# GpSimd in place of VectorE for the post-norm scaling at the joints of a four-FFN decoder trunk

**Profiler page.** One profiled execution on the slowest core, in us unless ns is written; L12 is line 12 of the kernel. 1 busy time (PEld: TensorE's weight loads), 2 busy tenths in 40 slices (PEclk: granted clock), 3 DMA queues, 4 the chain that ended last, 5 costly groups with the idle time before them and its releaser, 6 DMA issues.

```text
span 1428.4 us, 29450 instructions
## 1 busy us (share of the span) xinstructions
PE 1412.2 (99%) x11003; PEld 1346.2 (94%) x11003; DVE 889.8 (62%) x1480; ACT 742.7 (52%) x1218; POOL 161.9 (11%) x229
## 2 busy tenths in 40 slices
PE   9999999999999999999999999999999999999998
PEld 9999999999888999999999999999877699999998
DVE  6655535999888675554376555349755548655534
ACT  6555424788646565553265555346533346555423
POOL 0111000010110011110011111001144201111000
PEclk9999999999999999999999999999999999999999
DMA  6444443344242254444434444444599643444441
GB/s 242 163 149 151 153 154 136 119 152 146 100 155 98 89 177 147 147 147 148 147 119 166 154 151 147 154 147 150 187 293 285 212 156 118 169 152 150 147 147 67
DMA packets 50776, 221.01 MB, mean 155 GB/s; under 512 B 6705, under 2 KB 23474, under 8 KB 28802
## 3 DMA queue, kind: packets, MB, share of 16 engines
q1 hardware_dynamic: 38882, 189.07, 38.0%
q0 software_dynamic: 6192, 24.64, 5.2%
q10 hardware_dynamic: 5616, 6.16, 1.3%
HBM read 213.07 MB, written 6.77 MB: 154 GB/s over the span
## 4 chain that ended last, share of the span: by engine, by line
PE 94%; DVE 3%; ACT 2%; issue 1%; DMA 0%; DVEq 0%
PE psum L283 16%; PE psum L287 15%; PE psum L282 15%; PE psum L381 8%; PE psum L380 8%; PE psum L382 8%; PE psum L2681 2%; PE psum L2639 2%; PE psum L309 1%; PE psum L300 1%; PE psum L325 1%; PE psum L304 1%; PE psum L2510 1%; PE psum L311 1%; PE psum L315 1%; PE psum L1553 1%
## 5 line engine op out<-in xcount | busy, mean ns | idle before, releaser
L270 DVE TENSOR_TENSOR w_lo<-raw,w_hi 128x2048 fp32r<-128x2048 f32 x159 | 368.6, 2318 | 290.5 <-ACT w_hi L263 290.4
L263 ACT ACTIVATE w_hi<-raw 128x2048 fp32r<-128x2048 f32 x155 | 296.7, 1914 | 351.7 <-PE psum L382 207.8
L282 PE MATMUL psum<-h_hi,w_hi 128*128 128x320 f32 x1504 | 446.0, 310 | 0.0
L283 PE MATMUL psum<-h_lo,w_hi 128*128 128x320 f32 x1504 | 444.1, 309 | 0.0
L282 PEld LDWEIGHTS psum<-h_hi,w_hi 128*128 128x128 f32 x1504 | 282.1, 188 | 2.6 <-issue 1.3
L283 PEld LDWEIGHTS psum<-h_lo,w_hi 128*128 128x128 f32 x1504 | 283.4, 188 | 0.5
L287 PE MATMUL psum<-h_hi,w_lo 128*128 128x320 f32 x1504 | 251.3, 309 | 0.0
L287 PEld LDWEIGHTS psum<-h_hi,w_lo 128*128 128x128 f32 x1504 | 228.3, 188 | 0.3 <-DVE w_lo L270 0.3
L380 PE MATMUL psum<-hid_hi,w_hi 128*128 (+1 forms) x704 | 217.4, 309 | 0.0
L381 PE MATMUL psum<-hid_lo,w_hi 128*128 (+1 forms) x704 | 217.4, 309 | 0.0
L382 PE MATMUL psum<-hid_hi,w_lo 128*128 (+1 forms) x704 | 217.4, 309 | 0.0
(11 more groups left out here) (459 smaller groups left out, 1957.4 us busy)
## 6 DMA issues: line engine op xcount, KB each, us to landing
raw<-wts SPq DMA_DIRECT2D x161, 1024.0 KB, 4.8
h_plain<-cache_t POOLq DMA_DIRECT2D x44, 160.0 KB, 3.7
h_plain<-cache_t SPq DMA_DIRECT2D x44, 160.0 KB, 3.7
arena<-s POOLq DMA_DIRECT2D x4, 1024.0 KB, 7.2
sgs<-arena POOLq DMA_DIRECT2D x4, 1024.0 KB, 4.6
marena<-cache_t POOLq DMA_DIRECT2D x20, 160.0 KB, 4.0
marena<-cache_t SPq DMA_DIRECT2D x20, 160.0 KB, 3.6
raw<-cache_c SPq DMA_DIRECT2D x16, 128.0 KB, 4.2
```

The source lines that it names most:

```text
L263: act.activation(w_hi[c0 % 2][:, :], raw_of(c0, pair)[:, :], ACT.Copy).then_inc(hi_ready, 1)
L270: eng.tensor_tensor(w_lo[c0 % 2][:, :], raw_of(c0, pair)[:, :], w_hi[c0 % 2][:, :].bitcast(F32), ALU.subtract).then_inc(lo_ready, 1)
L282: pe.matmul(outs[n], wtile(w_hi, c0, tile0 + n * K + k), src_hi(k), start=(k == 0), stop=False)
L283: pe.matmul(outs[n], wtile(w_hi, c0, tile0 + n * K + k), src_lo(k), start=False, stop=False)
```

**Old kernel.**

| what | value |
|---|---|
| time, median of 3 runs | 1430.1 us (1429.97 to 1430.61) |
| span of the profiled execution | 1428.4 us |
| TensorE matmul busy | 1412.2 us (99%) |
| TensorE weight load busy | 1346.2 us (94%) |
| VectorE busy | 889.8 us (62%) |
| ScalarE busy | 742.7 us (52%) |
| GpSimd busy | 161.9 us (11%) |
| granted TensorE clock | 9 tenths or more in all 40 slices |
| chain that ended last | TensorE 94%, VectorE 3%, ScalarE 2% |

**Task.**

```python
def rmsnorm(x, g):
    xf = x.astype(jnp.float32)
    y = xf * lax.rsqrt(jnp.mean(xf * xf, axis=-1, keepdims=True) + EPS)
    return (y * g.astype(jnp.float32)).astype(x.dtype)

def swiglu(h, w_in, w_out):
    gu = h @ w_in
    return (jax.nn.silu(gu[..., :FFN_DIM]) * gu[..., FFN_DIM:]) @ w_out

...
        x = x + 0.5 * rmsnorm(swiglu(rmsnorm(x, norm_pre[layer, 0]), ffn_in[layer, 0], ffn_out[layer, 0]), norm_post[layer, 0])
        h = rmsnorm(x, norm_pre[layer, 1])
...
        x = x + rmsnorm(y, norm_post[layer, 1])
        x = x + 0.5 * rmsnorm(swiglu(rmsnorm(x, norm_pre[layer, 2]), ffn_in[layer, 1], ffn_out[layer, 1]), norm_post[layer, 2])
```

**Modification.** At the five joints GpSimd scales tiles 1 to 7 of `y` by `r_post`, in a new function `residual_pool`; tile 1 is done in two halves, each as its half of the norm is there. VectorE keeps the scaling of tile 0, the adds and the low parts. Tile 0's scaling now counts on `y_copied`, and `y_scaled` counts GpSimd's products alone. ScalarE makes the operand tiles 1 and 2 before the first square, and from then on each operand tile ahead of the square of the tile before. On GpSimd the new work stands right behind the weight cast of each joint. The last residual, after the sixth sub-layer, changes only in its counts.

```diff
@@ residual_dve
-            def scale(m):
-                if m in (1, 3, 5):
-                    dve.wait_ge(y_copied_act, 5 * s + (m + 1) // 2)
-                elif m > 5:
-                    dve.wait_ge(y_copied_act, 5 * s + m - 2)
-                dve.tensor_tensor(y[:, m, :], y[:, m, :], r_post[:, :], ALU.mult).then_inc(y_scaled, 1)
-
             def first_half(n):
                 t = HALF[n]
                 dve.wait_ge(rpost_ready, 2 * s + n + 1)
-                dve.tensor_tensor(y[:, 0, t], y[:, 0, t], r_post[:, t], ALU.mult).then_inc(y_scaled, 1)
+                dve.tensor_tensor(y[:, 0, t], y[:, 0, t], r_post[:, t], ALU.mult).then_inc(y_copied, 1)
+                dve.wait_ge(y_copied, 5 * s + 3 + n + 1)
                 if pre is not None:
-                    dve.wait_ge(y_scaled, (KT + 1) * s + n + 1)
                     high = dve.scalar_tensor_tensor(out=h_hi[:, 0, t], in0=y[:, 0, t], scalar=pre[1](0), in1=gx[:, t],
                                                     op0=ALU.mult, op1=ALU.add)
...
             def add(m):
-                dve.wait_ge(y_scaled, (KT + 1) * s + m + 2)
+                if m > 0:
+                    dve.wait_ge(y_scaled, KT * s + m + 1)
                 dve.tensor_tensor(x[:, m, :], x[:, m, :], y[:, m, :], ALU.add).then_inc(x_ready, 1)
...
-            for m in (1, 2):
-                scale(m)
+            for m in (1, 2, 0):
                 add(m)
-            add(0)
             for m in range(3, KT):
-                scale(m)
+                add(m)
                 if m == 3:
                     dve.wait_ge(x_ready, KT * s + 3)
                 low(m - 3)
-                add(m)
...
+        def residual_pool(pool, s):
+
+            def scale(m, t):
+                pool.tensor_tensor(y[:, m, t], y[:, m, t], r_post[:, t], ALU.mult).then_inc(y_scaled, 1)
+
+            pool.wait_ge(y_copied_act, 5 * s + 1)
+            pool.wait_ge(rpost_ready, 2 * s + 1)
+            scale(1, HALF[0])
+            pool.wait_ge(rpost_ready, 2 * s + 2)
+            scale(1, HALF[1])
+            for m in range(2, KT):
+                if m in (2, 4):
+                    pool.wait_ge(y_copied, 5 * s + m // 2 + 1)
+                else:
+                    pool.wait_ge(y_copied_act, 5 * s + ((m + 1) // 2 if m < 6 else m - 2))
+                scale(m, slice(0, TOK))
...
@@ pre_act
-            for m in (1, 2, 0, *range(3, KT)):
-                act.wait_ge(x_ready, KT * (s - 1) + (3, 1, 2)[m] if m < 3 else KT * (s - 1) + m + 1) if s else act.wait_ge(x_landed, 16)
-                if m > 0:
-                    act.activation(h_hi[:, m, :], x[:, m, :], ACT.Identity, scale=gain(m)).then_inc(h_hi_ready, 1)
-                if sums_last:
-                    act.activation(y[:, m, :], x[:, m, :], ACT.Square).then_inc(x_squared, 1)
...
+            def high(m):
+                act.wait_ge(x_ready, KT * (s - 1) + (m if m < 3 else m + 1))
+                act.activation(h_hi[:, m, :], x[:, m, :], ACT.Identity, scale=gain(m)).then_inc(h_hi_ready, 1)
+
+            def square(m):
+                if m == 0:
+                    act.wait_ge(x_ready, KT * (s - 1) + 3)
+                act.activation(y[:, m, :], x[:, m, :], ACT.Square).then_inc(x_squared, 1)
+
+            high(1)
+            high(2)
+            square(1)
+            high(3)
+            square(2)
+            square(0)
+            for m in range(4, KT):
+                high(m)
+                square(m - 1)
+            square(KT - 1)
...
@@ GpSimd's program, behind each second_high_pool
+            residual_pool(pool, 0)
```

More of the change, by code:

```diff
@@ L428, in last_sums_pe @@
             s = 5
-            pe.wait_ge(y_copied, 3 * (s + 1))
+            pe.wait_ge(y_copied, 5 * s + 3)
             for m in (0, 2, 1, 3):
@@ L434, in last_sums_pe @@
             for m in LAST_PE:
-                pe.wait_ge(y_scaled, (KT + 1) * s + (3 if m < 2 else 4))
+                pe.wait_ge(y_scaled, KT * s + (3 if m < 2 else 4))
                 pe.matmul(bank[m][:, 0:TOK], ident, y[:, m, :], start=False, stop=True).then_inc(y_done, 1)
@@ L447, in add @@
                 dve.tensor_tensor(x[:, lo:hi, :], x[:, lo:hi, :], y[:, lo:hi, :], ALU.add).then_inc(x_ready, hi - lo)
-            dve.wait_ge(y_copied, 3 * (s + 1))
+            dve.wait_ge(y_copied, 5 * s + 3)
             dve.wait_ge(y_copied_act, 5 * s + 3)
@@ L457, in last_residual_dve @@
             scale(4, slice(0, TOK))
-            dve.wait_ge(y_scaled, (KT + 1) * s + 5)
+            dve.wait_ge(y_scaled, KT * s + 5)
             add(4, 6)
@@ L463, in last_residual_dve @@
             for m in (6, 7):
-                dve.wait_ge(y_scaled, (KT + 1) * s + m)
+                dve.wait_ge(y_scaled, KT * s + m)
                 add(m, m + 1)
@@ L3054, in _ @@
             second_high_pool(pool, BASE["ffn1"] + 1)
+            residual_pool(pool, 1)
             ffn_pool(pool, 1)
             second_high_pool(pool, BASE["ffn2"] + 1)
+            residual_pool(pool, 2)
             ffn_pool(pool, 2)
             second_high_pool(pool, BASE["dq"] + 1)
+            residual_pool(pool, 3)
             pool.wait_ge(con_landed, 48)
@@ L3078, in _ @@
             second_high_pool(pool, BASE["ffn3"] + 1)
+            residual_pool(pool, 4)
             ffn_pool(pool, 3)
```

**Forecast.** TensorE was taken to bound the kernel; 0.63 us at four joints and 0.39 us at the fifth gave 2.9 us, less 0.2 us for VectorE beside GpSimd. Forecast 1427.4 us, range 1426.4 to 1429.6 us.

**After the run.** The edit cost 0.88% of the run time.

The changed kernel takes 1443.06 us (median of 5 runs, 1442.54 to 1443.92), the kernel before 1430.37 us beside it: 12.7 us slower, a ratio of 1.0088 (95% interval 1.0077 to 1.0099). The profiled spans are 1441.5 us and 1428.4 us, 13.1 us apart.

The account below looks back on a forecast made before the run.

Parts of the forecast that it names:

- What bounds the joints: Whole kernel: TensorE, busy 99% of the span; only its joint waits can be won, 3.5 us on ScalarE's operand tiles.
- The gain: Joints: shorter TensorE waits for operand tiles 1 and 3, 0.63 us at each of four, 0.39 us at the fifth.
- GpSimd's own pace: Joints: GpSimd takes 0.88 us per product, under TensorE's about 1.47 us, so the wait for tile 3 goes.
- the term for VectorE running beside GpSimd: Whole kernel: 0.2 us taken off the gain; VectorE's first half product took 0.36 us beside the cast, 0.33 us alone.
- a wait that the prediction had held to stay as it was: Joints: TensorE's 3.2 us in total on the first operand tile stays, as tile 0's half operations remain on VectorE.
- the strongest way to a loss: Joints: mutual slowing makes tile 0 0.4 us later at four, tile 1 gains nothing; about 1431.5 us, no own chance given.

**Why the prediction was wrong.**

The main cause: GpSimd's products and VectorE's operations of the joint, both reading SBUF (VectorE through two inputs), hold each other up. VectorE's add went from 0.48 to 1.15 us while GpSimd multiplied, and TensorE waited for what VectorE delivered late: the kernel went from 1430.37 to 1443.06 us. Two runs show it. With GpSimd products whose results nothing uses added to the kernel before, VectorE's operations on whole tiles stretched to 1.03 to 1.19 us, and the kernel took 1456.35 us, part of it a lower granted TensorE clock (0.84 in the first joint) after the longer waits. With the products of the changed kernel replaced by writes of GpSimd to the same places (the post-norm output left out), VectorE's adds were back at 0.48 us and the kernel took 1426.26 us. The Trainium skill, page "SBUF — State Buffer", section "Who interferes with whom", states this rule: a VectorE instruction with two SBUF inputs contends with a GpSimd instruction that reads SBUF, and not with one that only writes it. The trace agrees on both halves: 1.15 us an add beside products, which read, 0.48 us beside writes.

Point by point:

- What bounds the joints was right. The prediction held that TensorE's waits in the joints are all that can be won, 3.5 us of them on the operand tiles that ScalarE makes. With GpSimd writing instead of multiplying exactly these waits went, and the kernel was 3.8 us faster than before.
- The gain was summed to 2.9 us, from shorter waits of TensorE for operand tiles 1 and 3. That was right in kind if VectorE runs undisturbed, as the run with writes shows. That GpSimd's own pace (0.88 us a product) would not have cost anything was shown only up to 0.67 us a tile: with slower writes the kernel took 1426.44 us.
- The step that failed is the term for VectorE running beside GpSimd: the prediction took off 0.2 us for the whole kernel. By the runs the term is about 16.5 us: the kernel became 3.8 us faster where GpSimd only wrote, and 12.7 us slower where it multiplied (a cost of the products' slower pace, if there is one, is in this figure). The prediction had read the term from one half product of VectorE, 0.36 us beside GpSimd's weight cast and 0.33 us alone. That cast ended at 725.51 us and the half product began at 725.33 us, so the two met for 0.18 us only. The rows that the prediction used held no longer meeting of the two, and it took this absence for a low price.
- Elsewhere the trace before held longer meetings, which the prediction overlooked. In 13 places a product of GpSimd overlapped VectorE's low part of a weight chunk (L270, two inputs in SBUF). Twelve of these low parts took 2.62 to 2.66 us and one 2.40 us, where the others take about 2.29 us. The product had begun first and kept its 0.87 to 0.88 us, so this duration, too, was no figure for taking turns. In one place the cost fell on GpSimd: a copy of 8x320 took 2.96 us around a low part of VectorE that kept its 2.27 us, while two copies like it just before took 0.45 and 0.61 us. The rows of the first of the 13 meetings and of that copy (start us, us, engine):

```profile
29.42 0.88 POOL L837 TENSOR_TENSOR f_gu<-f_g,f_u 128x320 f32<-128x320 f32 x1 [2.68 <-DVE f_u L795]
...
29.79 2.66 DVE L270 TENSOR_TENSOR w_lo<-raw,w_hi 128x2048 fp32r<-128x2048 f32 x1 [0.51 <-ACT w_hi L263]
...
288.77 2.96 POOL L1344 COPY tmp<-tmp 8x320 f32<-8x320 f32 x1
...
289.14 2.27 DVE L270 TENSOR_TENSOR w_lo<-raw,w_hi 128x2048 fp32r<-128x2048 f32 x1
```

- The price by the trace after: tile 0's last three half operations took 0.53, 0.64 and 0.86 us instead of 0.39, 0.33 and 0.39 us, and TensorE waited 1.7 us instead of 0.8 us for the first operand tile, a wait that the prediction had held to stay as it was. Then four adds in a row took 4.4 us, so that the first low part came late (before, three products and three adds of VectorE stood ahead of it and took 2.7 us), and TensorE waited up to 1.8 us for it at each of five joints, 8.8 us in all, where it had not waited before. By total waits that is 4.2 us on the first operand tile, 1.0 us on ScalarE's tiles and 8.8 us on the first low part.
- The prediction named GpSimd and VectorE slowing one another as the strongest way to a loss. The mechanism was right, but it was sized at 1431.5 us: it put 0.4 us on tile 0 at four joints (0.9 us measured in one joint) and left out the low part behind the four adds.
- ScalarE's new order was right to be left without a price: alone it took 1430.54 us against 1430.06 us (ratio interval 0.9994 to 1.0013).

**What to carry to other kernels.**

Here VectorE ran at full pace where GpSimd only wrote, and where VectorE took its tile from PSUM. Beside GpSimd's writes VectorE's adds took 0.48 us; and in the trace before, three of VectorE's scaled copies out of PSUM took 1.46 us beside GpSimd's cast (at 486 us) and the same 1.46 us with GpSimd idle (at 1417 us). Two-input operations on both alternate, here one add and one product every 1.07 us. Before pricing such a move, look in the trace for a stretch where the two really overlap for the whole of an instruction, and read start and end of both; the trace before this change had such stretches away from the joints. If there is none, the trace gives no price, and the range has to hold the case in which both take turns. Price also what stands behind the delayed instructions in the engine's order: the dearest wait here was on the low part, which comes after four adds.

**What was not expected of the hardware.**

An add and a product took 1.07 us as a pair where their undisturbed records are 0.48 and 0.88 us (sum 1.36 us). So the records do overlap by about 0.3 us even while the two take turns, and both engines' records grow (add 0.48 to 1.15 us, product 0.88 to 1.1 us): a longer record of an instruction can hold a wait for the other engine that no row names as a wait. The copy of 2.96 us in the trace before is the plainest case: its record began 0.37 us before that of VectorE's low part and ended 0.3 us after it, at 291.73 us.

The Trainium skill, "SBUF — State Buffer", section "🔬 SBUF: two separate sides", calls it a lock for the whole instruction. That copy agrees with it; in the joint, whole records did not exclude each other, and by how much the locked part is shorter than the record was not measured.
